# Two transformer blocks on one core: in the first panel of a stage, contraction blocks outside and the two halves inside

## The chip, the cores and the metric

The kernel runs on one core of a Trainium2 chip. The metric is the device time of one execution in microseconds; the median of three executions is taken. A core has five engines that run their own instruction streams and wait for each other by semaphores: TensorE (matmuls; PE in the profile, PEld its weight loads), VectorE (DVE), ScalarE (ACT), GpSimd (POOL) and SyncE (SP, which issues the DMAs here).

## What is computed

256 tokens of width 1024 go through a two-layer block and then a one-layer block, all in float32. Each layer is a chain of norms, projections, mixers and residual sums:

```python
hn = rmsnorm(h, mix_norm[i])
h = h + mixer_ab(hn, ...)            # layer 0: stick-breaking attention and a gated recurrence
h = h + mixer_c(hn, ...)             # layer 1: sliding-window attention
h = h + conv_glu_ffn(rmsnorm(h, ffn_norm[i]), ffn_up[i], ffn_conv[i], ffn_conv_b[i], ffn_down[i])
gate = jax.nn.sigmoid(rmsnorm(h, ple_norm[i]) @ ple_gate[i])
h = h + gate * (p[i] @ ple_proj[i])
...
h = rms_norm(x, norm_g[layer])       # second block: three branches of one wide projection
y = (sigmoid(ma) * (out_a @ w_branch_a) + sigmoid(mb) * (out_b @ w_branch_b) + sigmoid(mc) * (out_c @ w_branch_c))
x = x + y @ w_out[layer]
```

Nearly all the arithmetic is matmuls of the 256 tokens with weights that are read once: some 40 M weights.

## The kernel before, in words

**Panels.** The weights are cut into 157 panels (`PANELS`) of 1 MB: 1024 contraction rows by 256 output columns for the kinds "T" and "F", 256 rows by 1024 columns for the kinds "BT" and "BF". Panels of one matrix form a stage (fb, qb, wo0, up0, down0, gate0, ks, vs, ...); panel number i of a stage has i = 0, 1, .... Kind "T" gives the output with tokens on the partitions, in two halves of 128 tokens (t); kind "F" gives it with columns on the partitions, in two halves of 128 columns (c). Both halves lie in one PSUM bank of 512 columns. A "T" or "F" panel is 48 matmuls of 256 columns: 2 halves x 8 contraction blocks (k) of 128 rows x 3 products.

**Three products.** Every operand is split in two parts, hi (rounded) and lo (the rest), and hi*hi, lo*hi and hi*lo are summed. For a weight panel SyncE loads `w_raw`, ScalarE writes `w_hi` (function `split`, line 1085), VectorE writes `w_lo` = raw - hi (line 1389), and TensorE's `panel` waits for w_lo. There are three buffers of each, so panel n + 3 is split after panel n has been multiplied. For the activations, TensorE transposes two blocks of h into a bank (`turn`, line 815), ScalarE writes the hi part with the norm's gain (line 1234: x_hi or y_hi, two buffers in turn), VectorE the lo part (line 1397: x_lo or y_lo). The norm's factor 1/rms is a per-token scale that is applied after the matmul.

**The order.** Each engine walks the same list of steps (`SCHEDULE`, written out by the function `schedule`) and does its part of each. A residual sum is made by a stage of four panels (wo0, gate0, wo1, gate1, wo2), written out by `producer`. As soon as a panel's 256 columns of h are summed, TensorE transposes them for the next stage: transposes 0 to 2 as steps of their own, the last one within the first panel of the next stage (the table `LATE_TURN`: up0, gate0, ks, up1, gate1, mk), when its loop comes to contraction block 4. For ScalarE the end of `producer` reads: the hi part of the last transpose (`turn_last`), the squares of h for the norm (line 1210), and then the splits of the next stage's second and third panels:

```python
if k and k not in TURNED_LATER:
    out.append(("turn_last", k))
out.extend(between.get(4, []))
out.extend([("square", k, 3), ("stats", k)])
out.extend([("split", first + 2 + RING), ("split", first + 3 + RING)])
```

**The first panel of a stage** (i = 0) is the one that waits for activations. In `panel` of the TensorE program `input_ready(k)` is called before block k of the first half: it emits the late transpose at k = 4 and waits for the lo part of that block (before blocks 0, 2, 4 and 6; one wait covers two blocks). The loop takes half 0 over all eight blocks and then half 1, which waits for nothing more. In wo0 and wo1 a part of the blocks (`HEAD_TILES`) is multiplied ahead, as `panel_head`. gate0 and gate1 come after the stage pp, whose transposes 0 to 2 stand ahead of the panel; in mk the transposes are of mem, the second block's memory, in qc and the stages behind it the input is complete long before, and in wo2 it is the branch sum y, whose parts come from VectorE (line 1396) without a transpose.

Of the kernel before, what the change touches and what calls it, by code (L numbers as in the profile page):

```python
# [14 lines left out]
P = 128  # L15
T = 256
TT = T // P
D = 1024
KT = D // P
# [292 lines left out]
ROWS_AFTER = {FIRST["fb"]: "mix0", FIRST["up0"]: "ffn0", FIRST["up1"]: "ffn1", FIRST["mv"]: "blk2"}  # L312
# [3 lines left out]
def block_program(nc, io, out_ap, known):  # L316
# [6 lines left out]
    with ExitStack() as ctx:  # L323
# [375 lines left out]
        def _(pe):  # L699
# [8 lines left out]
            def panel(n, head=False):  # L708

                stage, i, name, kind, _where = PANELS[n]  # L710
                xh, xl, k0, needs = XIN[stage]
                wh, wl = whi[n % RING], wlo[n % RING]
                parted = HEAD_TILES.get(n, 0)
                pe.wait_ge(*at(("lo", n)))

                def input_ready(k):

                    if k == 4 and n in LATE_TURN:
                        turn(LATE_TURN[n], 3)
                    for before in needs.get(k, ()):  # L720
                        pe.wait_ge(*at(before))
                if kind == "T":
                    b = pb(n)
                    if head or not parted:
                        claim(b, ("ev", n) if not stage.startswith("gate") else ("a", n))
                    wv = [w[:, :].rearrange("p (k n) -> p k n", k=KT) for w in (wh, wl)]
                    for t in range(TT):
                        for k in range(parted) if head else range(parted, KT):
                            if t == 0 and k == 2 and n - 1 in ROWS_AFTER:
                                norm_row(ROWS_AFTER[n - 1])  # L730
                            if t == 0 and i == 0:
                                input_ready(k)
                            for m, (x, w) in enumerate(((xh, 0), (xh, 1), (xl, 0))):

                                mm = pe.matmul(bank[b][:, t * 256:t * 256 + 256], x[:, k, t * P:(t + 1) * P], wv[w][:, k, :],  # L735
                                               start=(k == 0 and m == 0 and not (parted and t)), stop=(k == KT - 1 and m == 2),
                                               skip_group_check=parted > 0)
                    if head:
                        return
                elif kind == "F":  # L740
                    b = pb(n)
                    claim(b, ("ev", n))
                    wv = [w[:, :].rearrange("p (k n) -> p k n", k=KT) for w in (wh, wl)]
                    for c in range(2):
                        for k in range(KT):
                            if c == 0 and i == 0:
                                input_ready(k)
                            if c == 0 and k == 2 and n - 1 in ROWS_AFTER:
                                norm_row(ROWS_AFTER[n - 1])
                            for m, (x, w) in enumerate(((xh, 0), (xl, 0), (xh, 1))):  # L750
                                mm = pe.matmul(bank[b][:, c * 256:c * 256 + 256], wv[w][:, k, c * P:(c + 1) * P], x[:, k, :],  # L751
                                               start=(k == 0 and m == 0), stop=(k == KT - 1 and m == 2))
                elif kind == "BT":
                    last, l, down = n == last_of(stage), int(stage[-1]), stage.startswith("down")
                    if down:
                        pe.wait_ge(*at(("gl", l, 2 * i + 1)))
                    else:
                        input_ready(0)
                    out_bank = lambda t, half: 2 * t + half if down else ppb(l, t, half)
                    if i == 0:  # L760
                        for t in range(TT):
                            for half in range(2):
                                claim(out_bank(t, half), ("h", stage, t) if down else ("ev", FIRST[f"gate{l}"] + 2 * half + 1))
                    wv = [w[:, :].rearrange("p (k n) -> p k n", k=2) for w in (wh, wl)]
                    for t in range(TT):
                        for k in range(2):
                            for m, (x, w) in enumerate(((xh, 0), (xh, 1), (xl, 0))):
                                for half in range(2):
                                    mm = pe.matmul(bank[out_bank(t, half)][:, :], x[:, 2 * i + k, t * P:(t + 1) * P],  # L769
                                                   wv[w][:, k, half * 512:half * 512 + 512],  # L770
                                                   start=(i == 0 and k == 0 and m == 0), stop=(last and k == 1 and m == 2))
                        if last and t == 0:
                            mm.then_inc(*mark("product", ("tok0", stage)))
                else:
                    last = n == last_of(stage)
                    if i == 0:
                        input_ready(0)
                        for b in range(4):
                            claim(b, ("yb", stage[-1], b))
                    wv = [w[:, :].rearrange("p (k n) -> p k n", k=2) for w in (wh, wl)]  # L780
                    for f in range(KT):
                        for k in range(2):
                            for m, (x, w) in enumerate(((xh, 0), (xl, 0), (xh, 1))):

                                mm = pe.matmul(bank[f // 2][:, (f % 2) * 256:(f % 2) * 256 + 256],  # L785
                                               wv[w][:, k, f * P:(f + 1) * P], x[:, k0 + 2 * i + k, :],
                                               start=(i == 0 and k == 0 and m == 0 and f % 2 == 0),
                                               stop=(last and k == 1 and m == 2), skip_group_check=True)
                        if last and f % 2 and f < KT - 1:
                            mm.then_inc(*mark("product", ("summed", stage, f // 2)))  # L790
                mm.then_inc(*mark("product", ("pe", n), *([("summed", stage, 3)] if kind == "BF" and n == last_of(stage) else [])))

            def norm_row(k):

                pe.wait_ge(*at(("rstd", k)))
                claim(0, ("rows", k))
                for t in range(TT):
                    mm = pe.transpose(bank[0][:, t * P:(t + 1) * P], rstd[k][:, t:t + 1].to_broadcast([P, P]), ident[:, :])
                mm.then_inc(*mark("turned", ("tr", "rows", k)))
# [1094 lines left out]
```

## Time and profile before

| what | us |
|---|---|
| median of three executions | 1096.12 |
| lowest and highest | 1092.92, 1096.21 |
| the profiled execution: span from first to last instruction | 1095.9 |
| TensorE busy | 1018.6 (93%) |
| VectorE busy | 708.4 (65%) |
| ScalarE busy | 589.1 (54%) |
| GpSimd busy | 136.7 (12%) |

The profiled execution's own time is its span, 1095.9 us, and little lies around it: the median of the executions is 0.2 us more. A matmul's busy time overlaps with the next one's, so TensorE's work is read from the distance of starts, and its losses from the idle time before an instruction. In a timeline a row gives the start, the time until the end, engine, line, operation, tiles, shape and count, and in brackets the idle time of the engine just before it and what ended it.

### The profile page before, as it was taken

The numbers are of one execution on the slowest core, as the hardware profiler recorded it, in microseconds if no ns is written. First come the engines' busy times: TensorE is split into PE (matmuls) and PEld (weight loads), VectorE is DVE, ScalarE is ACT, GpSimd is POOL, SyncE is SP. The second block draws the span as 40 slices with busy tenths as digits, with TensorE's granted clock in tenths as the row PEclk, the third lists the DMA queues.
The fourth block names the chain that finished last, engine by engine and source line by source line (L and its number), as shares of the span: only waits on it lengthen the run. The fifth ranks groups of instructions, "written<-read, shape, count | busy, mean of one in ns | idle before, by whom it ended". The sixth has DMA issues, their size and how long they took to land.

```text
span 1095.9 us, 18790 instructions
## 1 busy us (share of the span) xinstructions
PE 1018.6 (93%) x7760; PEld 977.2 (89%) x7760; DVE 708.4 (65%) x1021; ACT 589.1 (54%) x908; POOL 136.7 (12%) x121
## 2 busy tenths in 40 slices
PE   6989789999995999769999999989999999999997
PEld 6989789999984889759999998888999999999996
DVE  5877656888871564774788884547464656845654
ACT  6645635666541365674666654376464655444332
POOL 3012401333320000000133330000100000000000
PEclk9999889999997999989999999999999999999999
DMA  9552216766569844602666655554635533555541
GB/s 315 177 175 78 77 40 153 204 189 182 174 150 218 307 153 137 181 2 77 175 182 192 184 170 197 196 177 155 222 122 159 180 123 116 192 193 189 173 156 42
DMA packets 188773, 177.66 MB, mean 162 GB/s; under 512 B 4014, under 2 KB 177552, under 8 KB 188688
## 3 DMA queue, kind: packets, MB, share of 16 engines
q1 hardware_dynamic: 185872, 167.92, 49.2%
q0 software_dynamic: 2784, 8.53, 4.0%
q8 instruction: 62, 1.02, 0.4%
q14 instruction: 23, 0.19, 0.1%
q10 hardware_dynamic: 32, 0.01, 0.0%
HBM read 172.25 MB, written 4.19 MB: 161 GB/s over the span
## 4 chain that ended last, share of the span: by engine, by line
PE 70%; ACT 11%; DVE 10%; issue 4%; DMA 4%; POOL 1%; ACTq 0%; SPq 0%; POOLq 0%; DVEq 0%
PE bank L751 35%; PE bank L735 18%; PE bank L769 9%; PE bank L785 4%; ACT w_hi L1085 3%; DMA w_raw<-in_ffn_down 3%; DVE w_lo L1389 2%; PE bank L815 1%; DMA w_raw<-in_ab_w_in 1%; ACT le L1181 1%; DMA h<-in_x 1%; ACT x_hi L1234 1%; ACT cc L1210 1%; DVE le_s L1717 1%; ACT le_s L1313 1%
## 5 line engine op out<-in xcount | busy, mean ns | idle before, releaser
L1389 DVE TENSOR_TENSOR w_lo<-w_raw,w_hi 128x2048 fp32r<-128x2048 f32 x157 | 358.8, 2289 | 206.9 <-ACT w_hi L1085 206.8
L1085 ACT ACTIVATE w_hi<-w_raw 128x2048 fp32r<-128x2048 f32 x157 | 299.9, 1914 | 276.9 <-PE bank L751 160.4
L751 PE MATMUL bank<-y_hi,w_hi 128*128 128x256 f32 x736 | 210.8, 286 | 4.7 <-DVE y_lo L1397 4.2
L751 PE MATMUL bank<-y_lo,w_hi 128*128 128x256 f32 x736 | 208.7, 284 | 0.0
L751 PE MATMUL bank<-y_hi,w_lo 128*128 128x256 f32 x736 | 206.7, 281 | 0.0
L735 PE MATMUL bank<-w_hi,x_hi 128*128 128x256 f32 x608 | 177.3, 292 | 11.3 <-DVE x_lo L1397 4.7
L735 PE MATMUL bank<-w_lo,x_hi 128*128 128x256 f32 x608 | 173.6, 286 | 0.0
L735 PE MATMUL bank<-w_hi,x_lo 128*128 128x256 f32 x608 | 173.5, 285 | 0.0
L751 PE MATMUL bank<-x_hi,w_hi 128*128 128x256 f32 x528 | 150.9, 286 | 0.0
L751 PE MATMUL bank<-x_lo,w_hi 128*128 128x256 f32 x528 | 149.8, 284 | 0.0
L751 PE MATMUL bank<-x_hi,w_lo 128*128 128x256 f32 x528 | 149.7, 284 | 0.0
L751 PEld LDWEIGHTS bank<-y_hi,w_hi 128*128 128x128 f32 x736 | 138.3, 188 | 6.6 <-DVE y_lo L1397 4.2
L751 PEld LDWEIGHTS bank<-y_hi,w_lo 128*128 128x128 f32 x736 | 139.7, 190 | 0.0
L751 PEld LDWEIGHTS bank<-y_lo,w_hi 128*128 128x128 f32 x736 | 139.1, 189 | 0.0
L735 PEld LDWEIGHTS bank<-w_hi,x_hi 128*128 128x128 f32 x608 | 118.2, 194 | 13.8 <-issue 6.7
L735 PEld LDWEIGHTS bank<-w_lo,x_hi 128*128 128x128 f32 x608 | 118.4, 195 | 0.1
L735 PEld LDWEIGHTS bank<-w_hi,x_lo 128*128 128x128 f32 x608 | 118.2, 194 | 0.0
L618 POOL TENSOR_TENSOR gf<-sgate,cc 128x256 f32<-128x256 f32 x44 | 84.4, 1918 | 177.2 <-ACT sgate L1106 177.2
L751 PEld LDWEIGHTS bank<-x_hi,w_hi 128*128 128x128 f32 x528 | 101.8, 193 | 0.1
L751 PEld LDWEIGHTS bank<-x_lo,w_hi 128*128 128x128 f32 x528 | 101.7, 193 | 0.1
L751 PEld LDWEIGHTS bank<-x_hi,w_lo 128*128 128x128 f32 x528 | 101.7, 193 | 0.0
L1484 DVE SCALAR_TENSOR_TENSOR cc<-conv_in,vecs,cc 128x254 f32<-128x254 f32 (+1 forms) x176 | 73.9, 483 | 0.0
(339 smaller groups left out, 1595.4 us busy)
## 6 DMA issues: line engine op xcount, KB each, us to landing
w_raw<-in_ffn_up SPq DMA_DIRECT2D x88, 512.0 KB, 5.2
w_raw<-in_w_in SPq DMA_DIRECT2D x37, 1024.0 KB, 5.3
w_raw<-in_ffn_down SPq DMA_DIRECT2D x22, 1024.0 KB, 5.0
w_raw<-in_ab_w_in SPq DMA_DIRECT2D x14, 1024.0 KB, 5.5
w_raw<-in_ple_gate SPq DMA_DIRECT2D x8, 1024.0 KB, 5.3
w_raw<-in_c_w_in SPq DMA_DIRECT2D x6, 1024.0 KB, 5.0
w_raw<-in_ab_w_out SPq DMA_DIRECT2D x4, 1024.0 KB, 5.2
w_raw<-in_c_w_out SPq DMA_DIRECT2D x4, 1024.0 KB, 5.3
```

The costliest lines, as they stand in the source:

```text
L618: pool.tensor_tensor(gf[i % 2][:, :], sgate[i % 2][:, :], cc[i % 3][:, 1, :], ALU.mult).then_inc(*mark("gated", ("gf", l, i)))
L735: mm = pe.matmul(bank[b][:, t * 256:t * 256 + 256], x[:, k, t * P:(t + 1) * P], wv[w][:, k, :], start=(k == 0 and m == 0 and not (parted a ...
L751: mm = pe.matmul(bank[b][:, c * 256:c * 256 + 256], wv[w][:, k, c * P:(c + 1) * P], x[:, k, :], start=(k == 0 and m == 0), stop=(k == KT - ...
L769: mm = pe.matmul(bank[out_bank(t, half)][:, :], x[:, 2 * i + k, t * P:(t + 1) * P], wv[w][:, k, half * 512:half * 512 + 512], start=(i == ...
L785: mm = pe.matmul(bank[f // 2][:, (f % 2) * 256:(f % 2) * 256 + 256], wv[w][:, k, f * P:(f + 1) * P], x[:, k0 + 2 * i + k, :], start=(i == ...
L815: mm = pe.transpose(bank[b][:, q * 256 + t * P:q * 256 + (t + 1) * P], src[:, t, kt * P:(kt + 1) * P], ident[:, :])
L1085: act.activation(whi[n % RING][:, :], raw[n % RAW][:, :], ACT.Copy).then_inc(*mark("weights_hi", ("hi", n)))
L1181: act.activation(dst, src, ACT.Exp, scale=scale, bias=s_neg[:, c:c + 1], accum_out=s_sum[:, c:c + 1]).then_inc(*mark("exponentials", ("e", ...
L1210: act.activation(dst, h[:, t, 256 * j:256 * j + 256], ACT.Square, accum_out=ssq[k][:, 4 * t + j:4 * t + j + 1]).then_inc(*mark("squared", ...
L1234: act.activation(DEST[k][0][:, kt, :], two(turn_bank(k, j))[:, q, :], ACT.Copy, scale=GAIN[k](kt)).then_inc(*mark("input_hi", ("xh", k, j)))
L1389: dve.tensor_tensor(wlo[n % RING][:, :], raw[n % RAW][:, :], plain(whi[n % RING][:, :]), ALU.subtract).then_inc(*mark("weights_lo", ("lo", ...
L1484: dve.scalar_tensor_tensor(v, conv_in[i % 2][:, c, 0:T - d], vec("ffn_conv", int(stage[-1]), tap)(c * FT + i), v, ALU.mult, ALU.add).then_ ...
```

## The change

For the first panel of each stage (i = 0) of the kinds "T" and "F", and for the parts of wo0 and wo1 that belong to it, the loop over the contraction blocks goes outside and the two halves inside: block 0 for both halves, block 1 for both halves, and so on. `input_ready(k)` and the late transpose stay where they were in the loop's terms, before block k of the first half. Both halves now accumulate in the bank at once, so only the very first matmul carries the flag that starts a sum. Other panels keep their order.

```diff
-                    for t in range(TT):
-                        for k in range(parted) if head else range(parted, KT):
-                            if t == 0 and k == 2 and n - 1 in ROWS_AFTER:
-                                norm_row(ROWS_AFTER[n - 1])
-                            if t == 0 and i == 0:
-                                input_ready(k)
-                            for m, (x, w) in enumerate(((xh, 0), (xh, 1), (xl, 0))):
...
-                                               start=(k == 0 and m == 0 and not (parted and t)), stop=(k == KT - 1 and m == 2),
-                                               skip_group_check=parted > 0)
+                    ks = range(parted) if head else range(parted, KT)
+                    shared = parted > 0 or i == 0
+                    for t, k in [(t, k) for k in ks for t in range(TT)] if i == 0 else [(t, k) for t in range(TT) for k in ks]:
+                        if t == 0 and k == 2 and n - 1 in ROWS_AFTER:
+                            norm_row(ROWS_AFTER[n - 1])
+                        if t == 0 and i == 0:
+                            input_ready(k)
+                        for m, (x, w) in enumerate(((xh, 0), (xh, 1), (xl, 0))):
...
+                                           start=(k == 0 and m == 0 and not (shared and t)), stop=(k == KT - 1 and m == 2),
+                                           skip_group_check=shared)
...
-                    for c in range(2):
-                        for k in range(KT):
-                            if c == 0 and i == 0:
-                                input_ready(k)
...
+                    for c, k in [(c, k) for k in range(KT) for c in range(2)] if i == 0 else [(c, k) for c in range(2) for k in range(KT)]:
+                        if c == 0 and i == 0:
+                            input_ready(k)
```

How it stands in TensorE's list, at up0 (y_hi and y_lo are the activations of this stage, w_hi and w_lo the weights, input_lo the semaphore of the lo parts). Before, from block 3 of the first half over the late transpose to the wait for its block 6:

```order
L751 MATMUL bank<-y_hi,w_hi_52 128x256
L751 MATMUL bank<-y_lo,w_hi_52 128x256
L751 MATMUL bank<-y_hi,w_lo_55 128x256
L815 MATMUL bank<-ident,h 128x128 [waits input_lo,residual,load_ident]
L815 MATMUL bank<-ident,h 128x128 x3
L751 MATMUL bank<-y_hi,w_hi_52 128x256 [waits input_lo]
L751 MATMUL bank<-y_lo,w_hi_52 128x256
L751 MATMUL bank<-y_hi,w_lo_55 128x256
L751 MATMUL bank<-y_hi,w_hi_52 128x256
L751 MATMUL bank<-y_lo,w_hi_52 128x256
L751 MATMUL bank<-y_hi,w_lo_55 128x256
L751 MATMUL bank<-y_hi,w_hi_52 128x256 [waits input_lo]
```

And now, block 3 of both halves, the transpose, and the start of block 4:

```order
L751 MATMUL bank<-y_hi,w_hi_52 128x256
L751 MATMUL bank<-y_lo,w_hi_52 128x256
L751 MATMUL bank<-y_hi,w_lo_55 128x256
L751 MATMUL bank<-y_hi,w_hi_52 128x256
L751 MATMUL bank<-y_lo,w_hi_52 128x256
L751 MATMUL bank<-y_hi,w_lo_55 128x256
L816 MATMUL bank<-ident,h 128x128 [waits input_lo,residual,load_ident]
L816 MATMUL bank<-ident,h 128x128 x3
L751 MATMUL bank<-y_hi,w_hi_52 128x256 [waits input_lo]
```

The transpose of line 815 (816 after the change) was row 1001 of TensorE's list and is row 1013 now; between it and the wait for block 6 stand 12 matmuls instead of 6, and behind that wait 12 instead of 30. The same shift by 12 rows is found at gate0 (2226 to 2238), ks (2426 to 2438), up1 (3038 to 3050), gate1 (4262 to 4274) and mk (4462 to 4474).

ScalarE's list is the same before and now but for line numbers. At up0 it reads now, from the hi part of transpose 2 (`turned` is the semaphore of the transposes, cc a tile that the squares are dropped into):

```order
L1235 ACTIVATE y_hi<-bank,vecs 128x256 [waits turned,vectors]
L1235 ACTIVATE y_hi<-bank,vecs 128x256
L1235 ACTIVATE y_hi<-bank,vecs 128x256 [waits turned,vectors]
L1235 ACTIVATE y_hi<-bank,vecs 128x256
L1211 ACTIVATE cc_88,small<-h 128x256 [waits squared,residual]
L1211 ACTIVATE cc_89,small<-h 128x256
L1086 ACTIVATE w_hi_53<-w_raw_50 128x2048 [waits product,panel_loaded1]
```

The third row is the one that waits for the late transpose; the last one writes the hi part of up0's second panel. Nothing moved here. The lists of VectorE, GpSimd and SyncE are unchanged as well.

## Rows read from the trace of the kernel before

**Rows 1.** The page, its parts 1, 4 and 5: busy time; the chain by engine; a group

```profile
PE 1018.6 (93%) x7760; PEld 977.2 (89%) x7760; DVE 708.4 (65%) x1021; ACT 589.1 (54%) x908; POOL 136.7 (12%) x121
...
PE 70%; ACT 11%; DVE 10%; issue 4%; DMA 4%; POOL 1%; ACTq 0%; SPq 0%; POOLq 0%; DVEq 0%
...
L1389 DVE TENSOR_TENSOR w_lo<-w_raw,w_hi 128x2048 fp32r<-128x2048 f32 x157 | 358.8, 2289 | 206.9 <-ACT w_hi L1085 206.8
```

**Rows 2.** List of waits of TensorE: who waited <- for whom: total us, times, longest

```profile
PE bank L735 <- DVE x_lo L1397: 4.7, 4, 1.2
...
PE bank L751 <- DVE y_lo L1397: 4.2, 5, 1.4
...
PE bank L735 <- DVE x_lo L1396: 1.4, 2, 0.9
```

**Rows 3.** The chain in order of time (start, us, what): up0 from its second panel on

```profile
185.62 120.23 PE bank L751 x1002
```

**Rows 4.** Timeline (start, us, engine, line, what, count [idle before, releaser]): up0, first panel

```profile
177.90 0.60 PE L815 MATMUL bank<-ident,h 128*128 128x128 f32 x4
...
178.62 0.84 ACT L1234 ACTIVATE y_hi<-bank,vecs 128x256 fp32r<-128x256 f32 x2 [1.03 <-PE bank L815]
...
180.14 3.71 ACT L1085 ACTIVATE w_hi<-w_raw 128x2048 fp32r<-128x2048 f32 x2
...
180.42 0.39 PE L751 MATMUL bank<-y_hi,w_hi 128*128 128x256 f32 x1 [0.89 <-DVE y_lo L1397]
...
182.08 4.50 DVE L1389 TENSOR_TENSOR w_lo<-w_raw,w_hi 128x2048 fp32r<-128x2048 f32 x2 [1.44 <-ACT w_hi L1085]
...
184.43 0.39 PE L751 MATMUL bank<-y_hi,w_hi 128*128 128x256 f32 x1 [0.21 <-DVE w_lo L1389]
```

**Rows 5.** Timeline, up1: its second panel's first matmul

```profile
529.04 0.39 PE L751 MATMUL bank<-y_hi,w_hi 128*128 128x256 f32 x1 [0.18 <-DVE w_lo L1389]
```

**Rows 6.** Timeline, gate0: ScalarE, VectorE's h, TensorE's next transposes

```profile
391.00 0.84 ACT L1234 ACTIVATE x_hi<-bank,vecs 128x256 fp32r<-128x256 f32 x2 [1.83 <-PE bank L815]
...
400.46 0.69 DVE L1538 TENSOR_TENSOR h<-gate,h 128x512 f32<-128x512 f32 x1
...
402.26 0.60 PE L815 MATMUL bank<-ident,h 128*128 128x128 f32 x4
```

**Rows 7.** Timeline, gate1: TensorE's transposes of mem

```profile
738.95 1.06 PE L815 MATMUL bank<-ident,mem 128*128 128x128 f32 x8 [0.87 <-ACT mem L1221]
```

**Rows 8.** Timeline, ks and the first matmul of vs

```profile
415.00 0.36 PE L735 MATMUL bank<-w_hi,y_hi 128*128 128x256 f32 x1
...
416.58 0.69 DVE L1538 TENSOR_TENSOR h<-gate,h 128x512 f32<-128x512 f32 x1
...
417.38 0.63 PE L815 MATMUL bank<-ident,h 128*128 128x128 f32 x4 [0.71 <-issue]
...
419.93 0.39 PE L735 MATMUL bank<-w_hi,y_hi 128*128 128x256 f32 x1 [0.83 <-DVE y_lo L1397]
...
421.58 4.50 DVE L1389 TENSOR_TENSOR w_lo<-w_raw,w_hi 128x2048 fp32r<-128x2048 f32 x2 [1.43 <-ACT w_hi L1085]
...
425.09 0.28 PE L735 MATMUL bank<-w_hi,y_hi 128*128 128x256 f32 x1
```

**Rows 9.** Stretches of ks and gate0: length, busy us by engine, granted clock, DMA share, GB/s

```profile
420.20:423.60 3.40, 3.40 (x18) 3.40 (x18) 2.02 (x1) 3.15 (x2) 0.68 (x1) 0.50 0.00 0
388.70:392.80 4.10, 2.82 (x22) 2.65 (x22) 2.37 (x6) 2.18 (x9) 0.00 (x0) 1.00 0.20 70
```

**Rows 10.** Timeline, mk: low part of the next weights, then its second panel

```profile
753.35 4.50 DVE L1389 TENSOR_TENSOR w_lo<-w_raw,w_hi 128x2048 fp32r<-128x2048 f32 x2 [1.44 <-ACT w_hi L1085]
...
756.17 0.36 PE L751 MATMUL bank<-y_hi,w_hi 128*128 128x256 f32 x1
```

**Rows 11.** Timeline, wo2: low part of the next weights, then its second panel

```profile
1067.67 4.50 DVE L1389 TENSOR_TENSOR w_lo<-w_raw,w_hi 128x2048 fp32r<-128x2048 f32 x2 [1.11 <-ACT w_hi L1085]
...
1070.32 0.28 PE L735 MATMUL bank<-w_hi,x_hi 128*128 128x256 f32 x1
```

More of the change, by code:

```diff
@@ L726, in panel @@
                     wv = [w[:, :].rearrange("p (k n) -> p k n", k=KT) for w in (wh, wl)]
-                    for t in range(TT):
-                        for k in range(parted) if head else range(parted, KT):
-                            if t == 0 and k == 2 and n - 1 in ROWS_AFTER:
-                                norm_row(ROWS_AFTER[n - 1])
-                            if t == 0 and i == 0:
-                                input_ready(k)
-                            for m, (x, w) in enumerate(((xh, 0), (xh, 1), (xl, 0))):
-                                mm = pe.matmul(bank[b][:, t * 256:t * 256 + 256], x[:, k, t * P:(t + 1) * P], wv[w][:, k, :],
-                                               start=(k == 0 and m == 0 and not (parted and t)), stop=(k == KT - 1 and m == 2),
-                                               skip_group_check=parted > 0)
+                    ks = range(parted) if head else range(parted, KT)
[6 more added lines that the diff above has]
+                        for m, (x, w) in enumerate(((xh, 0), (xh, 1), (xl, 0))):
+                            mm = pe.matmul(bank[b][:, t * 256:t * 256 + 256], x[:, k, t * P:(t + 1) * P], wv[w][:, k, :],
+                                           start=(k == 0 and m == 0 and not (shared and t)), stop=(k == KT - 1 and m == 2),
+                                           skip_group_check=shared)
                     if head:
@@ L743, in panel @@
                     wv = [w[:, :].rearrange("p (k n) -> p k n", k=KT) for w in (wh, wl)]
-                    for c in range(2):
-                        for k in range(KT):
-                            if c == 0 and i == 0:
-                                input_ready(k)
[L748 to L752, printed above, removed]
+                    for c, k in [(c, k) for k in range(KT) for c in range(2)] if i == 0 else [(c, k) for c in range(2) for k in range(KT)]:
+                        if c == 0 and i == 0:
+                            input_ready(k)
+                        if c == 0 and k == 2 and n - 1 in ROWS_AFTER:
+                            norm_row(ROWS_AFTER[n - 1])
+                        for m, (x, w) in enumerate(((xh, 0), (xl, 0), (xh, 1))):
+                            mm = pe.matmul(bank[b][:, c * 256:c * 256 + 256], wv[w][:, k, c * P:(c + 1) * P], x[:, k, :],
+                                           start=(k == 0 and m == 0 and not (i == 0 and c)), stop=(k == KT - 1 and m == 2),
+                                           skip_group_check=i == 0)
                 elif kind == "BT":
```

## The prediction

> **What bounds the kernel now.** I began with the page. TensorE is busy 93% of the span, and the chain that ended last runs over it for 70% [rows 1]; so what counts is where its stream of matmuls is broken, and what ends each break. The list of waits names those that this change can reach: first panels whose activations come too late (x_lo or y_lo, line 1397) stop TensorE for 4.7 and 4.2 us [rows 2]. All of it sits in six panels that hold a late transpose (up0, gate0, ks, up1, gate1, mk) and in wo2. The other 23 first panels wait for no block in their middle: there 48 matmuls change places at the same pace, which I cost at nothing. The pace is 120.23 us for 1002 matmuls, 0.12 us each [rows 3].
>
> The timeline of up0 shows what a break hangs on [rows 4]. After 12 matmuls comes the transpose (177.90), ScalarE waits for it (1.03 us) and writes y_hi (178.62), then squares h, then makes w_hi of the NEXT panel (180.14); VectorE makes its w_lo (182.08), and TensorE, done with up0, waits 0.21 us for just that (184.43). So up0 is not held by its own inputs alone: the second panel's weights stand in ScalarE's queue behind this transpose, and they are what comes last.
>
> **What the change does, part by part.** It adds and removes no instruction and no DMA; the dropped start flag of the second half is a bit in a matmul. In six panels it puts 24 matmuls ahead of the transpose where 12 stood, so the transpose, and all that ScalarE and VectorE do behind it, comes 12 x 0.12 = 1.44 us later. In return 12 matmuls, not 30, are left behind the last input: that input comes 1.44 us later, 18 x 0.12 = 2.16 us less work follows, and the panel itself ends 0.72 us earlier. What each place is worth depends on which of the two its successor needs.
>
> *up0 and up1.* The successor needs the weights, which come last already [rows 4, 5]. y_hi, squares, w_hi and w_lo follow one another behind the transpose, so 184.43 becomes 185.87: +1.44 us, and the same at up1 (wait of 0.18 us, 529.04): **+2.88** together. Behind it 1002 matmuls run without a gap [rows 3], so nothing takes it back. The panel itself would end at 180.42 + 1.44 + 12 x 0.12 = 183.3, which leaves TensorE 2.6 us idle.
>
> *gate0.* Its successor's weights are long there, and it wins 0.72 us. But ScalarE goes on from the transpose (391.00, after 1.83 us of waiting) without a rest through sixteen squares and readouts, a weight split and a table load to the sigmoid, and VectorE ends h at 400.46 + 0.69 = 401.15 [rows 6]. That becomes 402.59. The next transpose of h stands behind gate0's second panel at 402.26 and needs this h; today it comes 1.1 us early, now 0.33 us late, and with the hand-over (0.11 us, as at ks: h ends at 416.58 + 0.69 = 417.27, the transposes start at 417.38 [rows 8]) I take **+0.4**.
>
> *gate1.* The same chain, but here it also carries the squares and the scaling of mem, and TensorE's transposes of mem wait for it already: 0.87 us on ScalarE's mem [rows 7]. All of it moves: **+1.44**. TensorE's pause there grows to 0.87 + 0.72 + 1.44 = 3.0 us.
>
> *ks.* Its transpose could go after 12 matmuls, but waits 0.71 us for h (417.38). With 24 matmuls ahead TensorE gets there at 415.00 + 24 x 0.12 = 417.9, so it is only 0.5 us later. The first w_lo ends at 421.58 + 2.29 = 423.87 [rows 1, 8]; that becomes 424.37, and vs starts at 424.4. Today vs starts at 425.09, because after the pauses of ks TensorE ran 3.4 us at a granted clock of 0.50, the 1.2 GHz level [rows 8, 9], and 18 matmuls took 0.213 instead of 0.12 us (1.7 us). So **-0.7** against this execution.
>
> *mk.* The second panel starts at 756.17 today, after eight transposes; its w_lo ends at 753.35 + 2.29 = 755.64, half a microsecond ahead [rows 10]. With 1.44 us it ends at 757.08, and the panel starts at 757.14: **+0.97**.
>
> *wo2.* No transpose here: the inputs come from VectorE whatever TensorE does. Its waits go (1.4 us, line 1396 [rows 2]), and it ends some 1.6 us earlier; but the next panel's w_lo ends at 1067.67 + 2.29 = 1069.96, so instead of at 1070.32 it starts at 1070.03 [rows 11]: **-0.3**.
>
> Sum so far: 2.88 + 0.4 + 1.44 - 0.7 + 0.97 - 0.3 = +4.7 us.
>
> *The queues passed.* SyncE loads the next raw panel when a w_lo frees its buffer, so those loads move by the same 1.44 us; in the up stages no matmul waits for one [rows 3]. GpSimd's reciprocal root and its small loads behind it move too, and keep their distance to the second panel, which moves with them. Nothing more is added for either.
>
> *The clock.* This the trace shows only in part. Up0, up1 and ks now get a pause of 2.6 us before the second panel, with one of 0.4 us just ahead of it. Two rows bound what follows. At gate0 two pauses of 1.2 us left the granted clock at 1.00; at ks pauses of 0.71, 0.11 and 0.83 us, with transposes between, were followed by 0.50 for 3.4 us [rows 8, 9]. So the price is between 0 and 1.7 us at each of three places. The new pauses are longer than those of ks, so I expect the lower level at most of them; but a part of each slow stretch would lie in the pause, where it costs nothing. I take 0.7 each, **+2.1**. At gate1 it costs next to nothing, since mk then waits for y_lo (up to 1.4 us [rows 2]) anyway.
> The Trainium skill ("TensorE: Matmul & The Clock Gate", in its table "Why this matters for your kernels") warns of long idle gaps between bursts of matmuls, after which the engine falls back to the lower clock. By that rule, if the pauses of up0, up1 and ks don't count as long, the sum would stay at +4.7. The trace speaks for more: at ks the clock fell though no gap was over 0.83 us.
>
> **Sum:** +6.8 us on the profiled execution (1095.9 us), so 1102.7; that execution is 0.2 us under the median of the runs (1096.12), which makes **1102.9**.
>
> **Rivals.** *(a) The first panel's own end decides: faster.* If the second panels' weights were ready in time, each of the six would give back 0.72 us (4.3), the slow stretch of ks would go (up to 1.7), and wo2 would give 1.6: 7.6 us, so 1088.5. This decides if w_lo is over 2.2 us earlier than it is today (1.44 + 0.72). For it: 8.9 us of waits on x_lo and y_lo are there to be filled. Against it: the waits of 0.21 and 0.18 us for w_lo [rows 4, 5] say that it is last even now, and the split can't pass the transpose in ScalarE's queue. 7%.
> *(b) The delay is taken up later: no change.* If the up stages were held by something else, their 2.88 us and the clock's 1.4 there would vanish, and +2.5 would stay: 1098.6. Against it stand 1002 matmuls without a gap. It would also be the outcome if gate1's chain had slack that I overlooked. 13%.
> *(c) Slower, but of another size.* Without any slow stretch +4.7, so 1100.8 (20 of the 80 in a hundred that the forecast has); with all three in full +9.8, so 1105.9 (15 of them). It is the same mechanism; both ends belong to the forecast.
> That the change doesn't do what it says is excluded: the lists of instructions show the transposes 12 matmuls later.
>
> **How the numbers follow.** The forecast, (c) included, has 80%. A run of this kernel can be told from no change at about 0.3%, 3.3 us: faster is under 1092.8, slower over 1099.4. The forecast lies wholly above, (a) wholly below, (b) between: slower 0.80, same 0.13, faster 0.07. For the range I take the ends of (c), 1100.8 and 1105.9, add 0.6 above, and below go to 1097.5: the runs of before already differ by 3.3 us (1092.92 to 1096.21), and half of (b) is held that way. Range 1097.5 to 1106.5.
>
> **What would show it.** Right: ScalarE waits some 1.4 us longer for the late transpose in up0, up1, gate0, gate1 and mk; TensorE's wait for w_lo (line 1389) at the second panels of up0 and up1 grows from 0.2 to over 2 us while its wait for y_lo halves; mem's transposes wait 3 us instead of 0.87; wo2's waits for x_lo vanish and one for w_lo takes their place. Wrong: w_lo is there when the first panel ends, or the transposes of up0 keep their distance to the panel's start. If the granted clock stays at 1.00 after these pauses, the mechanism stands and only the clock's term goes.

## The result, and the profile after

| | us |
|---|---|
| before, median of 4 executions | 1095.47 (1092.92 to 1096.21) |
| changed, median of 4 executions | 1101.41 (1100.9 to 1106.13) |
| ratio | 1.0066, 95% interval 1.0043 to 1.009 |
| changed, the profiled execution: span | 1099.4 |
| the same execution's own time | 1101.15 |

The change makes the kernel slower by 0.66%, that is 7.2 us by the ratio and 5.9 us between these medians. Of the executions after the change both the span and the time are known: the time is some 1.75 us above the span.

TensorE's busy time fell a little against [rows 1], so the loss is idle time. The profile page of the changed kernel:

```profile
PE 1017.0 (93%) x7760; PEld 976.2 (89%) x7760; DVE 707.9 (64%) x1021; ACT 588.5 (54%) x908; POOL 136.6 (12%) x121
```

The list of waits says where. TensorE's waits in the changed kernel (who waited <- for whom: total us, times, longest):

```profile
PE bank L751 <- DVE w_lo L1390: 6.1, 3, 2.3
...
PE bank L736 <- DVE w_lo L1390: 3.4, 2, 2.3
PE bank L736 <- DVE x_lo L1398: 3.3, 4, 1.1
PE bank L816 <- ACT mem L1222: 3.0, 1, 3.0
...
PE bank L751 <- DVE y_lo L1398: 1.7, 4, 0.5
...
PE bank L736 <- DVE x_lo L1397: 0.2, 1, 0.2
```

Against [rows 2] the waits for the inputs shrank: y_lo from 4.2 to 1.7 us, x_lo (line 1397 before, 1398 now) from 4.7 to 3.3, wo2's x_lo (1396, now 1397) from 1.4 to 0.2. In their place stand waits for w_lo, 6.1 and 3.4 us (in the kernel before each of those second panels waited 0.2 us or not at all), and mem's 3.0. The waits changed their name and grew.

Up0 in the changed kernel, to be held beside [rows 4] (start, us, engine, line, what, [idle before, releaser]):

```profile
179.21 0.60 PE L816 MATMUL bank<-ident,h 128*128 128x128 f32 x4
...
179.93 0.84 ACT L1235 ACTIVATE y_hi<-bank,vecs 128x256 fp32r<-128x256 f32 x2 [2.47 <-PE bank L816]
...
181.45 5.50 ACT L1086 ACTIVATE w_hi<-w_raw 128x2048 fp32r<-128x2048 f32 x3
...
181.73 0.39 PE L751 MATMUL bank<-y_hi,w_hi 128*128 128x256 f32 x1 [0.51 <-DVE y_lo L1398]
...
183.39 4.50 DVE L1390 TENSOR_TENSOR w_lo<-w_raw,w_hi 128x2048 fp32r<-128x2048 f32 x2 [1.44 <-ACT w_hi L1086]
...
185.74 0.39 PE L751 MATMUL bank<-y_hi,w_hi 128*128 128x256 f32 x1 [2.33 <-DVE w_lo L1390]
```

Everything is there as before, later. The transpose comes after 24 matmuls, ScalarE waits 2.47 us for it instead of 1.03, the input is awaited for 0.51 us instead of 0.89, and then TensorE has finished the panel and waits 2.33 us for the w_lo of the second one, which stands in the queue behind the transpose. 185.74 instead of 184.43.

The other places, in the same view. Gate0 [rows 6]:

```profile
391.56 0.84 ACT L1235 ACTIVATE x_hi<-bank,vecs 128x256 fp32r<-128x256 f32 x2 [3.25 <-PE bank L816]
...
401.02 0.69 DVE L1539 TENSOR_TENSOR h<-gate,h 128x512 f32<-128x512 f32 x1
...
401.81 0.41 PE L816 MATMUL bank<-ident,h 128*128 128x128 f32 x2 [1.00 <-issue]
```

ScalarE now waits 3.25 us, h ends at 401.02 + 0.69 = 401.71, and the next transposes, which before came 1.1 us behind their h, follow at once: they wait for it now (1.00 us, put down to "issue"). Ks and the start of vs [rows 8]:

```profile
416.15 0.69 DVE L1539 TENSOR_TENSOR h<-gate,h 128x512 f32<-128x512 f32 x1
...
417.49 0.60 PE L816 MATMUL bank<-ident,h 128*128 128x128 f32 x4
...
420.02 0.39 PE L736 MATMUL bank<-w_hi,y_hi 128*128 128x256 f32 x1 [0.50 <-DVE y_lo L1398]
...
421.67 4.50 DVE L1390 TENSOR_TENSOR w_lo<-w_raw,w_hi 128x2048 fp32r<-128x2048 f32 x2 [1.44 <-ACT w_hi L1086]
...
424.02 0.39 PE L736 MATMUL bank<-w_hi,y_hi 128*128 128x256 f32 x1 [2.32 <-DVE w_lo L1390]
```

Transposes of mem in gate1 [rows 7], and the second panels of up1, mk and wo2 [rows 5, 10, 11]:

```profile
741.68 1.94 PE L816 MATMUL bank<-ident,mem 128*128 128x128 f32 x8 [3.02 <-ACT mem L1222]
```

```profile
530.33 0.39 PE L751 MATMUL bank<-y_hi,w_hi 128*128 128x256 f32 x1 [2.33 <-DVE w_lo L1390]
```

```profile
759.81 0.39 PE L751 MATMUL bank<-y_hi,w_hi 128*128 128x256 f32 x1 [1.44 <-DVE w_lo L1390]
```

```profile
1073.76 0.39 PE L736 MATMUL bank<-w_hi,x_hi 128*128 128x256 f32 x1 [1.06 <-DVE w_lo L1390]
```

To get each place's own cost I take the start of the same matmul in both traces and see by how much the difference grows across the place:

| place | predicted us | measured us |
|---|---|---|
| up0 | +1.44 | +1.44 |
| gate0, up to the next transposes | +0.4 | +0.42 |
| ks, up to vs | -0.7 | -0.62 |
| up1 | +1.44 | +1.42 |
| gate1, up to mk | +1.44 | +1.44 |
| mk | +0.97 | +0.92 |
| wo2 | -0.3 | -0.2 |
| sum of the places | +4.7 | +4.8 |
| the clock, up0 + ks + up1 | +2.1 | 0 in this profile |

The spans differ by less than the sum, 3.5 us: between up0's second panel and gate0 the changed kernel gained 2.2 us, and between vs and up1 it lost 0.9. Neither lies at a place that the change touches: the second falls within the attention of layer 1, where the kernel before, profiled again (group 5), is 1.1 us behind its own first profile too; the first is taken up in the last section.

The clock's term is missing in this execution. Stretches behind the three long pauses (length, busy us by engine, granted clock, DMA share, GB/s):

```profile
185.70:189.10 3.40, 3.36 (x28) 3.36 (x29) 3.40 (x3) 2.22 (x4) 0.00 (x0) 1.00 0.69 181
424.00:427.40 3.40, 3.38 (x28) 3.38 (x29) 3.40 (x2) 1.97 (x2) 0.00 (x0) 1.00 0.63 197
530.30:533.70 3.40, 3.37 (x28) 3.37 (x29) 3.40 (x3) 2.16 (x4) 0.00 (x0) 1.00 0.61 176
```

All at 1.00, the 2.4 GHz level.

### The profile page after: what moved, and what is told of

The parts are those of the page before. It is cut to its first block and busy times, and to the rows that moved or that the text cites. A ratio compares the mean times of both kernels' runs of the same rounds, so it can differ in the third digit from the quotient of the medians.

```text
span 1099.4 us, 18790 instructions
## 1 busy us (share of the span) xinstructions
PE 1017.0 (93%) x7760; PEld 976.2 (89%) x7760; DVE 707.9 (64%) x1021; ACT 588.5 (54%) x908; POOL 136.6 (12%) x121
## 5 line engine op out<-in xcount | busy, mean ns | idle before, releaser
L751 PE MATMUL bank<-y_hi,w_hi 128*128 128x256 f32 x736 | 208.5, 283 | 7.8 <-DVE w_lo L1390 6.1
```

## Experiments

Theory: the late transpose gates the second panel's weights, so the time follows the number of matmuls ahead of it, 0.12 us each. Rivals: the alternation itself costs (order of accumulation, start flags, something in the 23 other panels); or it is the clock; or the loss is in one stage. Ratios are to the kernel before, run on the same chip beside it; the interval is 95%.

**1. How many matmuls stand ahead of the transpose.** The new loop, with the transpose moved back to where 12 matmuls precede it, and to where 18 do:

```diff
-                    if k == 4 and n in LATE_TURN:
+                    if k == 2 and n in LATE_TURN:
```

> The change's loop order, but the late transpose goes before block 2 of the first half, so that 12 matmuls stand ahead of it, as in the kernel before. Theory (the transpose carries ScalarE's and VectorE's chain to the next weights): the chain is back at its old time, up0, up1 and gate1 cost nothing, and what the loop order gives shows: gate0 -1.0, ks -1.15, mk -0.5, wo2 -0.3 us, so about 2.9 us under the kernel before (ratio 0.997), and 8 to 9 us under the change. TensorE's wait for w_lo at the second panel of up0 grows to about 1.1 us, since the panel now ends before the weights are there. Rival (the order itself costs, by two open sums in one bank or by the new pauses): it stays at the change's time, some 1101 us.

Measured (run e1): 1096.37 us, 0.9993 (0.9983 to 1.0004), 12 executions. The whole loss is gone. By place the trace gives what was expected: up0 0.00, gate0 -1.0, ks -1.1, up1 0.0, gate1 0.0, mk -0.5, wo2 -0.2, together -2.8. TensorE's wait for w_lo at up0 is 1.69 us, not the 1.1 that I had written; group 4 shows why. In the medians no gain shows; group 5 accounts for a part of it, as the -1.1 of ks was measured against an execution that had the 0.50 clock there.

```diff
-                    if k == 4 and n in LATE_TURN:
+                    if k == 3 and n in LATE_TURN:
```

> The change's loop order with the late transpose before block 3: 18 matmuls ahead of it. Theory: half of the shift, 0.72 us, at up0, up1 and gate1 (+2.2), gate0 -0.3, ks -1.15, mk +0.25, wo2 -0.3: about 0.7 us over the kernel before (ratio 1.0006). The three places of the transpose (12, 18, 24 matmuls ahead) should lie nearly on a line of some 3.7 us a step. Rival: as the change, 1101 us.

Measured (run e2): 1098.33 us, 1.0024 (1.001 to 1.0039), 12 executions; by place +0.7 at up0, up1 and gate1 each, -0.3 gate0, -1.1 ks, +0.2 mk, -0.2 wo2, together +0.7 as expected. The ratio is 1.9 us more than that (0.0024 x 1096 = 2.6), but lies between those of 12 and 24, as the theory wants. My sum had left out the clock: up0, ks and up1 still pause for 2.33 us here, and behind the pause at ks this profile has the granted clock at 0.50 for 3.4 us, which costs vs some 1.5 us and stands in none of the places.

**2. The old loop with a later transpose.** The kernel before, transpose before block 6 (18 matmuls ahead), so the delay without the alternation:

```diff
-                    if k == 4 and n in LATE_TURN:
+                    if k == 6 and n in LATE_TURN:
```

> The kernel before with its old loop order (half 0 over all blocks, then half 1) and only the late transpose moved, from before block 4 to before block 6: 18 matmuls ahead of it instead of 12. Theory: slower than the kernel before, by 0.72 us at up0, up1, gate0 and gate1 and by 1.6 at mk, ks unchanged: +4.5 us, near 1100 (ratio 1.004). Rival (the new loop order costs): no change against the kernel before, 1095.5 us.

Measured (run e3): 1111.51 us, 1.0145 (1.0129 to 1.0162). The sign is the theory's, the size is not: I had expected less than a third of it. Up0 in this run:

```profile
178.88 0.38 PE L751 MATMUL bank<-y_hi,w_hi 128*128 128x256 f32 x1 [0.50 <-DVE y_lo L1397]
...
179.69 0.60 PE L815 MATMUL bank<-ident,h 128*128 128x128 f32 x4
...
182.21 0.58 PE L751 MATMUL bank<-y_hi,w_hi 128*128 128x256 f32 x1 [1.92 <-DVE y_lo L1397]
```

Two things were left out of that sum. The transpose had covered block 4's own wait for an input, which now shows (0.50 us); and between the transpose and block 6 stands nothing, so TensorE waits 1.92 us there with 30 matmuls still to come: the whole chain from transpose to y_lo lies open in each of the six panels. The granted clock then fell, too, in five of them (two of the rows):

```profile
181.70:185.10 3.40, 2.89 (x13) 2.89 (x14) 1.93 (x5) 3.40 (x4) 2.51 (x5) 0.50 0.15 29
396.70:400.10 3.40, 3.40 (x19) 3.40 (x18) 0.33 (x2) 3.22 (x12) 0.39 (x1) 0.50 0.02 5
```

So what a moved transpose costs depends on two distances: how much stands ahead of it, and how much between it and its first reader. The alternation doubles both.

**3. The changed kernel again, twice,** for the clock.

> The changed kernel once more, for the granted clock behind the pauses of up0, ks and up1 and for the pace of the up stages. If the lower clock there is the rule and the first profile was an exception, one or more of the three second panels starts at 0.213 us a matmul and the time is above 1101.4 us; if it is the exception, all three run at 0.12 us again and the time is 1101 us. The pace of up0's later panels was 0.120 us in the trace of before and 0.118 in that of the change: if the change makes it, it is 0.118 again; if it falls by chance, it may be either.

Measured (run e4): 1103.33 us, 1.0066 (1.0042 to 1.009), the same ratio as in the first comparison. Places: +1.41, +0.43, -0.62, +1.42, gate1 +2.48, mk +0.92, wo2 -0.2.

> The changed kernel a third time, for one more profile. In its first profile the granted clock stayed at 1.00 after the pauses of up0, ks and up1, in its second it fell to 0.50 for 3.4 us at up0. If the clock's term is a matter of chance with a price of 1.5 us where it falls, one more profile shows it at none or one of the three places; if my term of 0.7 us at each were right, at least one is due in each profile. The places' own delays (up0 +1.4, gate0 +0.4, up1 +1.4, gate1 +1.4, mk +0.9) are the same again.

Measured (run e11): one execution, 1106.33 us; places +1.40, +0.42, -0.62, +1.42, +1.42, +0.94, -0.2. The first of the two had the lower level behind up0's pause, the second behind those of ks and of up1. First the former, with a stretch of equal length a little later, then the latter:

```profile
187.20:190.60 3.40, 3.40 (x18) 3.40 (x17) 3.40 (x3) 1.59 (x4) 0.00 (x0) 0.50 1.01 279
193.90:197.30 3.40, 3.40 (x31) 3.40 (x31) 3.40 (x6) 3.38 (x4) 0.00 (x0) 1.00 1.20 290
```

```profile
427.20:430.60 3.40, 3.23 (x15) 3.23 (x16) 3.40 (x3) 2.12 (x2) 0.00 (x0) 0.50 0.62 199
536.40:539.80 3.40, 3.40 (x18) 3.40 (x18) 3.16 (x3) 1.83 (x3) 0.00 (x0) 0.50 0.72 210
```

18 matmuls instead of 31 (15 where the stretch begins within the pause): 13 x 0.12 = 1.6 us. By the start of the same matmul behind the stretch, against the first profile, the three cost 1.5, 1.4 and 1.5 us. In three profiles of the changed kernel that is three of nine pauses, 1.5 us an execution on average, against my +2.1. The runs e2, e5 and e7 have five more pauses of 2.3 us at these places, and the lower level at three of them, each time at ks: six of fourteen. At gate1's pause of 3.02 us each of the three profiles has such a stretch too; no cost shows where it lasts 3.4 us, and 1.0 us the one time that it lasted 6.8 (gate1 +2.48).

**4. One link, one stage, one set of panels.** The transpose back to 12 in up0 and up1 alone:

```diff
-                    if k == 4 and n in LATE_TURN:
+                    if k == (2 if stage.startswith("up") else 4) and n in LATE_TURN:
```

> The changed kernel, but in up0 and up1 alone the late transpose stands before block 2, so that 12 matmuls precede it as in the kernel before; gate0, ks, gate1 and mk keep 24. My theory (the second panel's weights stand behind the transpose) takes the two up terms away, 2 x 1.44 = 2.88 us: in the trace the second panels of up0 and up1 start as early as before after their stage's start (wait for w_lo at most 0.3 us), while gate1's mem transposes still wait 3 us and mk's second panel starts 0.9 us later than before. Time some 2.9 us under the changed kernel (1101.4 to 1103.3), so 1098.5 to 1100, ratio to the kernel before 1.002 to 1.004. Rival: the loss comes from anywhere in the inner loop (the alternation of the two halves itself, or the clock), then the two up stages are worth no more than a third of it, 1.5 to 2.3 us, or the up stages show the loss with 12 matmuls too; ratio over 1.0045.

Measured (run e5): 1098.49 us, 1.003 (1.0011 to 1.005). Up0 +0.01, up1 0.00; the other places as in the changed kernel. One number of the expectation was wrong: the wait for w_lo is 1.70 us, not under 0.3, though the second panel starts when it did. The panel itself ends earlier (no wait for y_lo any more), and that time turned into a wait for w_lo:

```profile
184.46 0.39 PE L751 MATMUL bank<-y_hi,w_hi 128*128 128x256 f32 x1 [1.70 <-DVE w_lo L1390]
```

The link from transpose to weights broken: the split of the second panel ahead of the late transpose's part on ScalarE and VectorE, the transposes still after 24.

```diff
+        early = stage != "wo2"
         if k and k not in TURNED_LATER:
-            out.append(("turn_last", k))
-        out.extend(between.get(4, []))
+            out.extend([("split", first + 2 + RING), ("turn_last", k)])
+        elif early:
+            out.extend(between[4][:-1] + [("split", first + 2 + RING)] + between[4][-1:])
...
-        out.extend([("split", first + 2 + RING), ("split", first + 3 + RING)])
+        out.extend([("split", first + 3 + RING)] if early else [("split", first + 2 + RING), ("split", first + 3 + RING)])
```

> The changed kernel, its late transposes after 24 matmuls, but for ScalarE and VectorE the weight split of the next stage's second panel stands ahead of the late transpose's hi part instead of behind it (gate1: ahead of the last transpose of mem). This breaks the one link that my theory rests on. Theory: w_hi and w_lo of the second panel are ready before the first panel ends, the waits for w_lo of 2.3 us at up0, up1 and vs are gone or under 0.4 us, and the panel's own end decides: against the changed kernel -1.7 at up0, -1.7 at up1, -1.3 at ks, -0.8 at mk. The chain to gate0's h and to mem is not shorter, it gets up to 0.4 and 1.4 later as in the changed kernel or more, as the split (2.3 us on ScalarE) now lies ahead of it. Sum some -5 against the changed kernel if it adds nothing there: 1096.5, ratio 1.000 (0.997 to 1.003). Rival: the hi part itself is what comes last; then the split ahead of it delays it (the y_lo waits in up0 and up1 grow from 0.5 towards 2 us) and the time stays at or over that of the changed kernel, ratio 1.006 or more.

Measured (run e6): 1097.42 us, 1.0016 (1.0001 to 1.0032). Against the changed kernel -1.8 at up0, -1.75 at up1, -1.45 at ks, -0.8 at mk; gate0 and gate1 keep their +0.42 and +1.43. So the link is the cause of those four terms. Up0 in this run:

```profile
178.42 0.60 PE L818 MATMUL bank<-ident,h 128*128 128x128 f32 x4
178.50 2.29 DVE L1392 TENSOR_TENSOR w_lo<-w_raw,w_hi 128x2048 fp32r<-128x2048 f32 x1 [0.93 <-ACT w_hi L1088]
...
179.13 0.84 ACT L1237 ACTIVATE y_hi<-bank,vecs 128x256 fp32r<-128x256 f32 x2 [0.66 <-PE bank L818]
...
180.71 0.87 DVE L1400 SCALAR_TENSOR_TENSOR y_lo<-bank,vecs,y_hi 128x256 fp32r<-128x256 f32 x2
...
181.64 0.39 PE L753 MATMUL bank<-y_hi,w_hi 128*128 128x256 f32 x1 [1.21 <-DVE y_lo L1400]
```

The w_lo is now ready (178.50 + 2.29 = 180.79) long before the panel ends, and the panel waits 1.21 us for its own y_lo, which stands behind that w_lo on VectorE: a part of the rival's mechanism is there as well, at a smaller price.

The new order only in panels without a late transpose (a flag `turned` in place of i == 0):

```diff
+                    turned = i == 0 and n not in LATE_TURN
...
-                    for t, k in [(t, k) for k in ks for t in range(TT)] if i == 0 else [(t, k) for t in range(TT) for k in ks]:
+                    for t, k in [(t, k) for k in ks for t in range(TT)] if turned else [(t, k) for t in range(TT) for k in ks]:
```

> The new loop order only in the first panels that hold no late transpose (wo0, wo1 with their heads, wo2, qc and so on); the six panels with one keep the order of the kernel before. My prediction put all these panels at nothing but for wo2's -0.3 us: ratio 0.9997, within 0.9985 to 1.001, and each of the six places starts its second panel with the wait that it had before. Rival: the alternation itself costs something (the sums by place of the kernels so far lie 0.7 to 2.1 us under what the medians show), then this kernel is 1.0 to 2.0 us slower, ratio 1.001 to 1.002.

Measured (run e10): 1097.38 us, 1.0007 (0.9991 to 1.0023), 12 executions. By place 0.00 at all six panels and -0.2 at wo2. The medians can't tell -0.2 from +2 us; the trace shows no place at which the alternation costs anything. By ratio every variant here lies 0.7 to 2.8 us above the sum of its places. Run e3, which keeps the old order, has this too (+13.2 by place, +15.9 by ratio), so it is not peculiar to the alternation. The clock and the stretch of group 5 account for a part; what the rest is, these runs don't show.

**5. The kernel before, once more.**

> The kernel before once more, for a second profile of it: is the granted clock of 0.50 at ks, on which a term of -0.7 us rests, there in every execution, and is the pace of 120 ns a matmul in up0 and 119.8 in up1? If the stretch at ks belongs to its pauses (0.71, 0.11 and 0.83 us), it is there again and vs starts 9.05 to 9.1 us after gate0's last panel ends; if it falls by chance, the clock is 1.00 there and vs starts at once behind the first w_lo, about 1.1 us earlier. Pace: 117.5 to 117.8 in one of the two stages would show that the kernel before has both paces as well. Time 1096, ratio 1.000.

Measured (run e8): 1094.74 us, 0.999 (0.9964 to 1.0016). At ks the clock stayed at 1.00 this time, and vs waited 0.20 us for w_lo instead:

```profile
420.20:423.60 3.40, 3.40 (x29) 3.40 (x30) 1.96 (x2) 3.31 (x2) 0.69 (x1) 1.00 0.00 0
```

```profile
424.09 0.39 PE L735 MATMUL bank<-w_hi,y_hi 128*128 128x256 f32 x1 [0.20 <-DVE w_lo L1389]
```

So the stretch of [rows 9], and 1.15 us with it, comes in some executions only (of the three profiles with the old order and the old place of the transpose at ks, in two: the first one and that of run e10). Against an execution without it the changed kernel loses 0.5 us at ks instead of gaining 0.6.

**6. A version that is faster.** The theory says that the same loop gains when the transpose goes early: the new order with the transpose after 6 matmuls.

```diff
-                    if k == 4 and n in LATE_TURN:
+                    if k == (3 if stage == "ks" else 1) and n in LATE_TURN:
```

> The changed kernel with the late transpose before block 1, so after 6 matmuls instead of 24 (in ks, where it has to wait for h, before block 3). Theory by the same sums, against the kernel before: up0 -0.72, up1 -0.72, gate0 -1.4, gate1 -0.72, ks -1.1, mk -1.1, wo2 -0.3, together -6 in the trace, so 1090, ratio 0.9945. After the kernel with the transpose before block 2, whose -2.9 by place did not show in the medians (ratio 0.9993), I expect less in them: 0.995 to 0.999. In the trace: y_lo waits in up0 and up1 gone, w_lo waits again at most 0.3 us. Rival: TensorE reaches the transpose before h is summed; then it waits there with 6 matmuls behind it idle, the gain is lost at the front (waits of 0.7 us or more ahead of line 816 in up0, up1, gate0, gate1) and the ratio is 1.000 to 1.003.

Measured (run e7): 1090.78 us, 0.9951 (0.9933 to 0.9968). By place -0.69, -1.47, -1.15, -0.68, -0.72, -1.20, -0.2: -6.1. Behind the pause of 2.33 us at ks the clock fell in this profile, some 1.5 us that the sum leaves out. The wait for w_lo at up0 is 1.0 us, more than the 0.3 I had written, for the same reason as in the run on the up stages. What is left is again the split, and it can go earlier: behind the producer's third panel, where ScalarE and VectorE rest (4.4 and 2.9 us ahead of up0 in the run just shown).

```diff
             out.append(("panel", first + j))
+            if j == 2 and stage in ("wo0", "gate0", "wo1"):
+                out.append(("split", first + 2 + RING))
...
-        out.extend([("split", first + 2 + RING), ("split", first + 3 + RING)])
+        out.extend([("split", n) for n in (first + 2 + RING, first + 3 + RING) if ("split", n) not in out])
```

> The kernel with the late transpose before block 1 (ratio 0.9951), in which, for wo0, gate0 and wo1, ScalarE and VectorE now split the weights of the next stage's second panel behind the producer's third panel, so ahead of the late transpose, where both engines rest for some microseconds; gate1 and wo2 are as they were. Theory: in that kernel the second panels of up0 and up1 still wait 1.0 us each for w_lo and vs waits 2.3 us; these waits go, since y_lo is there earlier. Sum -4.3 us at most, against it: 1086.5 to 1088, ratio to the kernel before 0.991 to 0.993. Rival: the split delays the sums of h or the parts of the third panel's columns, so that the waits only change their name (y_lo or the next transposes wait 1 us or more), or the third panels' weights come too late; ratio 0.995 or more.

Measured (run e9): 1087.52 us, 0.9925 (0.9907 to 0.9943), 8.2 us under the kernel before, within the expected span and the best of all. By place -1.77 at up0, -1.48 gate0, -3.64 ks, -1.83 up1, -0.70 gate1, -1.20 mk, -0.2 wo2, together -10.8. Three rows of its list of waits:

```profile
PE bank L753 <- DVE y_lo L1400: 1.5, 1, 1.5
...
PE bank L738 <- DVE w_lo L1392: 1.1, 1, 1.1
...
PE bank L818 <- ACT mem L1224: 1.6, 1, 1.6
```

The waits of line 753 for w_lo, 6.1 us in the changed kernel (there line 751), are gone. The 1.5 us for y_lo lie in mk and the 1.1 us for w_lo in wo2, whose splits the edit leaves alone.

No run has the old order with the transpose after 6 matmuls or with the early split. So the two runs of this group show what the moves and the new order give together, not what the new order gives by itself.

## Why the prediction was right, and where it was not

*The mechanism.* The chain transpose, y_hi, squares, w_hi, w_lo was right and is shown from two sides: with the transposes left late and the split taken out of their way, up0, ks, up1 and mk get back 0.8 to 1.8 us each (run e6); and with 6, 12, 18 and 24 matmuls ahead of the transpose and the same loop, the ratio goes 0.9951, 0.9993, 1.0024, 1.0066 (in the first of them ks has 18). That is 4.2 us a step on average (0.0115 x 1096 / 3) against 3.3 to 4.1 by place.

*The places.* Every term was within 0.1 us of the trace. The weak one is ks: -0.7 was worked out against an execution with the 0.50 stretch, and against one without it (group 5) it is +0.5. Wo2's own waits fell from 1.4 to 0.2 us and did not vanish, which changed nothing, as w_lo came last there.

*The clock.* The mechanism was right and the size was off: +2.1 was to come as 0.7 at "most of" three places; measured are 1.5 us where it falls, and it falls at one of three on average, so +1.5. That the lower level would come at most of them, because the new pauses are longer than those of ks, is the step that failed. The first profile alone would have said 0. The rule of the Trainium skill that stood beside it ("TensorE: Matmul & The Clock Gate", table "Why this matters for your kernels": long idle gaps let the clock fall) would have left +4.7, if pauses of 2.3 us don't count as long. At gate1's pauses of 3.02 to 3.05 us, the longest at the places of this change, the clock fell in five of six profiles (runs e2, e5 and e6 have them too). Behind 2.3 us it fell six times in fourteen, behind 1.92 us five times in six (run e3), behind 1.65 to 1.69 us not once in three (up0, ks and up1 of run e1), and in the old order behind 0.83 us at most twice in three. So the length of a single gap does not settle it. What does, these runs don't show.

*The sum.* Places +4.8, clock +1.5, gate1's one case in three 0.3: 6.6 us, against 6.8 forecast and 7.2 (4.7 to 9.9) by the ratio. That these lie so close is in part luck: the clock's term was 0.6 us too large, gate1's 0.3 was put at next to nothing, and the term of ks holds against one of two kinds of execution. The median, 1101.41, is 1.5 us under the forecast; 0.65 of that is the median of before, which came down to 1095.47 with a fourth execution, and the rest is within the scatter of either kernel.

*The base.* I put the profiled execution of before at its span, 1095.9, and so 0.2 us under the median. Executions of the changed kernel show their own time 1.75 us above their span, so by that it was rather near 1097.6, 1.5 above. The forecast didn't suffer, as it came to the median plus the change either way, but the sentence was wrong.

*The rivals.* (a) needed the second panels' weights in time; run e6 made them so and shows that then the next in line is y_lo. (b) held nowhere: the up stages were not held by something else; taking the two up terms away (run e5) brought 1.0066 down to 1.003.

## What to carry to other kernels

An interleaved loop that halves the wait for late inputs also doubles the work ahead of whatever is emitted from inside it; before swapping loops, list what the loop body issues for others and what stands behind that in their queues. When an input's wait is at the head of the list, look for what would be late next: here the second panel's weights, 0.2 us behind. Together with the swap, the transpose after 6 matmuls gave 0.5% and the early split made that 0.75%; whether these moves need the swap at all was not tested.

## What the runs showed that I had not expected

The up stages have two paces. The same list of instructions, the same granted clock (1.00 over 110 us of either stage), and 1002 matmuls take 120.23 us in one stage and 118.02 in the other; the chain of waits of the kernel before in its second profile (start, us, what), up0 and up1:

```profile
185.96 120.23 PE bank L751 x1002
...
530.44 118.02 PE bank L751 x1002
```

In its first profile both had 120.2 us ([rows 3] for up0). Over the thirteen profiles up0 had the quicker pace in five, among them the changed kernel's first, and up1 in four, with no relation to the variant (of the three profiles of the changed kernel two have it in up0 and one in up1); it is worth 2.2 us each time, and hides an effect of that size in a single pair of profiles. Its cause stays open. The comparison by place, with the start of the same matmul in both traces, is what made effects of 0.4 us readable next to it.
